# Spare products, merged state products and score strips in a hybrid RWKV-7 / HGRN2 step

## The edit

Three edits. (1) `spare(n)` issues n products of two constant tiles into a bank whose content nothing reads, at places of the last two RWKV passes where TensorE waits: 40 in pass LAST and 28 in the one after it. (2) The two sets of 64 products of the sequences' states with 16 columns each (`sample_rows`, once for the solve, once for the outputs) become one set of 64 with 32 columns; ScalarE takes both halves with two copies ahead of the solve, and half of the sequences' state update moves ahead of the mean. (3) In HGRN the diagonal and the four fine levels are computed only within four strips of 32 frames, in four different banks; VectorE collects them in a tile `near` of 32 columns a head, and four masked copies (`near_scores`) put the strips into the scores, which are cleared once.

```diff
@@ RWKV, ScalarE
-                    copy(flat(o_[:, :, :]), bank[:, 6, :]).then_inc(RT_out, 1)
+                    copy(bt[:, :, :].rearrange("p j (b c) -> p (j b) c", c=BLK), from_states(0)).then_inc(RT_out, 1)
+                    copy(o_[:, :, :].rearrange("p j (b c) -> p (j b) c", c=BLK), from_states(1)).then_inc(o_copied, 1)
...
-                if 0 <= c:
+                if 0 <= c < LAST:
                     take_o(c)
@@ RWKV, TensorE
-            def sample_rows(bk, which):
+            def sample_rows():
                 for b in range(NS):
                     for j in range(PAIRS):
                         for q in range(2):
-                            ins = mm(bank[half(q), bk, j * P + b * BLK:j * P + (b + 1) * BLK],
+                            at = j % 2 * 2 * P + b * 2 * BLK
+                            ins = mm(bank[half(q), 6 + j // 2, at:at + 2 * BLK].rearrange("p (w c) -> p w c", c=BLK),
                                      S_samples[half(q), b, j, :],
-                                     AR[half(q), LAST % 2, j, which, b * BLK:(b + 1) * BLK], start=True, stop=True)
-                return [ins]
+                                     AR[half(q), LAST % 2, j, :, b * BLK:(b + 1) * BLK], start=True, stop=True)
+                return ins
 
             def sample_solve():
...
-                sample_rows(6, 0)[0].then_inc(RT_mm, 1)
+                sample_rows().then_inc(RT_mm, 1)
+                spare(6)
                 pe.wait_ge(RT_out, 1)
+                pe.wait_ge(o_copied, NT)
                 for j in range(PAIRS):
-                    ins = turn(bank[:, 7, j * P:(j + 1) * P], o_[:, j, :], g.ident[:, :])
+                    ins = turn(bank[:, 7, j * P:(j + 1) * P], bt[:, j, :], g.ident[:, :])
                 ins.then_inc(RT_mm, 1)
+                spare(6)
                 pe.wait_ge(R_added, 2 * c + 2)
...
                 ins.then_inc(U_mm, 2)
+                spare(6)
                 pe.wait_ge(U_done, 2 * c + 2)
 
-            def sample_update():
+            def sample_update(parts):
                 c = LAST
                 pe.wait_ge(e_done, 2)
-                pe.wait_ge(o_done, NT)
-                for i in range(4):
+                if parts[-1] > 1:
+                    pe.wait_ge(o_done, NT)
+                for i in parts:
...
+            def spare(n, bk=0):
+                for _ in range(n):
+                    mm(bank[:, bk, 0:P], g.ones64[:, :], g.ident[:, :], start=True, stop=True)
...
                     sixteenth(t)
+                if t == LAST:
+                    spare(6)
                 if back:
                     state_rows(c, 1)
...
+                if t == LAST:
+                    spare(6)
                 if back:
                     solve(c, 1)
...
+                if t == LAST:
+                    spare(6)
                 if back:
                     update(c, 1)
...
                     outputs(c)
+                if c == LAST:
+                    sample_update((0, 1))
                 if mid and t < LAST:
                     turn_and_cross(t, 2, T4_done, S8_mm)
+                if t == LAST:
+                    spare(12)
                 if 0 <= c:
                     mean(c)
...
+                if t >= LAST:
+                    spare(10, 0 if t == LAST else 4)
                 if 0 <= c:
                     variance(c)
                 if c == LAST:
-                    sample_update()
+                    sample_update((2, 3))
@@ HGRN, VectorE
             def diagonal(t):
                 dve.wait_ge(gram0, t + 1)
                 if t:
-                    dve.wait_ge(o_mm, t)
-                tt(att, heads(4), bc(g.level_mask[:, 4, :], 1, HC), ALU.mult).then_inc(att0, 1)
+                    dve.wait_ge(att_done, t)
+                else:
+                    dve.wait_ge(near_set, 5)
+                tt(near, near_bank(4), bc(near_mask[:, 4, :], 1, HC), ALU.mult).then_inc(att0, 1)
...
             def scores(t, i):
                 dve.wait_ge(gram_mm, 4 * t + i + 1)
-                take(6 - 2 * (i % 2), g.level_mask[:, i, :]).then_inc(att_out, 1)
+                dve.wait_ge(att_out if i else att0, 4 * t + i if i else t + 1)
+                nc.vector.copy_predicated(near, bc(near_mask[:, i, :], 1, HC).bitcast(mybir.dt.uint32),
+                                          near_bank(NEAR_BANK[i])).then_inc(att_out, 1)
+
+            def near_scores(t):
+                dve.wait_ge(att_out, 4 * t + 4)
+                if t < LAST:
+                    dve.wait_ge(att_far, t + 1)
+                else:
+                    dve.wait_ge(cleared, 2)
+                for r in strips:
+                    ins = nc.vector.copy_predicated(att[r, :, r], bc(near_mask[r, 5, :], 1, HC).bitcast(mybir.dt.uint32),
+                                                    near[r, :, :])
+                ins.then_inc(att_done, 1)
@@ HGRN, TensorE
             def gram_of(t, i):
...
-                else:
-                    pe.wait_ge(att_out, 4 * t + i - 1)
                 for h in range(HC):
-                    ins = mm(bank[:, b + h // 4, h % 4 * P:(h % 4 + 1) * P], KQ[:, h, :], KQ[:, h, :], start=True, stop=True)
+                    for r in strips:
+                        ins = mm(near_bank(NEAR_BANK[i])[r, h, :], KQ[:, h, r], KQ[:, h, r], start=True, stop=True)
                 ins.then_inc(gram_mm, 1)
...
             def outputs(t):
-                pe.wait_ge(att_out, 4 * t + 4)
+                pe.wait_ge(att_done, t + 1)
                 pe.wait_ge(Qe_done, t + 1)
```

More of the change, by code:

```diff
@@ L1468, in rwkv_tiles, with from_states @@
         QS = [(q, s) for q in range(2) for s in range(2)]
+        def from_states(which):
+            return bank[:, 6:8, :].rearrange("p a c -> p (a c)").rearrange("p (x w c) -> p x w c", w=2, c=BLK)[:, :, which, :]
         @block.sync
@@ L2089, in outputs @@
                                          start=True, stop=True)
-                else:
-                    sample_rows(7, 1)[0].then_inc(OS_mm, 1)
-                    return
-                ins.then_inc(OS_mm, 1)
-            def sample_rows(bk, which):
+                    ins.then_inc(OS_mm, 1)
+            def sample_rows():
                 for b in range(NS):
@@ L2839 @@
 FINE = (8, 4, 2, 1)
+STRIP = 32
+NEAR_BANK = (6, 4, 7, 5)
 def hgrn(nc, g, A, out_p, out_s, following):
@@ L2866, in hgrn @@
         dec = small[:, 0:HC * NB].rearrange("p (h b) -> p h b", b=NB)
+        near = small[:, HC * NB:HC * NB + HC * STRIP].rearrange("p (h c) -> p h c", c=STRIP)
+        near_mask = small[:, HC * NB + HC * STRIP:HC * NB + HC * STRIP + 6 * STRIP].rearrange("p (i c) -> p i c", c=STRIP)
         sums_r, far, mask_e = g.decay_sums, g.far[:, :], g.row_half
@@ L2876, in hgrn @@
          H_mm, S_done, o_mm, o_done, osq_done, ss_mm, var1, rs_done, normed, out_done, Ve_done, seq_new,
-         Qodd_done, inter_mm, inter_out) = ph.sems(
+         Qodd_done, inter_mm, inter_out, near_set, att_done, cleared) = ph.sems(
             "loaded0 loaded1 late_in lf_low lfT lf_out vT v_out X_mm E_done "
             "krem_done dec_done Qe_done KQ_done kT k_out gram0 gram_far gram_mm att0 att_far att_out "
-            "H_mm S_done o_mm o_done osq_done ss_mm var1 rs_done normed out_done Ve_done seq_new Qodd_done inter_mm inter_out")
+            "H_mm S_done o_mm o_done osq_done ss_mm var1 rs_done normed out_done Ve_done seq_new Qodd_done inter_mm inter_out near_set att_done cleared")
         loaded = (loaded0, loaded1)
@@ L2908, in halves, with near_bank @@
             return v[:, :, 0, :], v[:, :, 1, :]
+        strips = [slice(i * STRIP, (i + 1) * STRIP) for i in range(P // STRIP)]
+        def near_bank(b):
+            return bank[:, b, 0:HC * STRIP].rearrange("p (h c) -> p h c", c=STRIP)
         Q_e = Qe, buffer_of(LAST, "rem")
@@ L3078, in level, with set_near_masks, clear @@
                 ins.then_inc(KQ_done, 1)
+            def set_near_masks():
+                for r in strips:
+                    ins = nc.vector.tensor_copy(near_mask[r, 0:5, :], g.level_mask[r, :, r])
+                ins.then_inc(near_set, 1)
+                dve.wait_ge(near_set, 1)
+                tt(near_mask[:, 5, :], near_mask[:, 0, :], near_mask[:, 1, :], ALU.add).then_inc(near_set, 1)
+                for i in range(2, 5):
+                    dve.wait_ge(near_set, i)
+                    tt(near_mask[:, 5, :], near_mask[:, 5, :], near_mask[:, i, :], ALU.add).then_inc(near_set, 1)
+            def clear():
+                nc.vector.memset(att, 0.0).then_inc(cleared, 1)
             def diagonal(t):
@@ L3093, in far_scores @@
                 dve.wait_ge(gram_far, 3 * t + 3)
-                dve.wait_ge(att0, t + 1)
+                dve.wait_ge(cleared, 1)
                 take(4, far).then_inc(att_far, 1)
@@ L3098, in scores @@
                 dve.wait_ge(gram_mm, 4 * t + i + 1)
-                dve.wait_ge(att_far if i == 0 and t < LAST else att0 if i == 0 else att_out,
```

(15 more changed lines are left out.)

## What the kernel has to compute

```python
def rwkv7_scan(r, decay, k, v, kk, a, s0):          # 8 heads x 64
    def step(s, inp):
        r_t, d_t, k_t, v_t, kk_t, a_t = inp
        sa = jnp.einsum('bhvk,bhk->bhv', s, -kk_t)
        s = (s * d_t[:, :, None, :] + sa[..., None] * (kk_t * a_t)[:, :, None, :]
             + v_t[..., None] * k_t[:, :, None, :])
        return s, jnp.einsum('bhvk,bhk->bhv', s, r_t)
...
def gla_chunked(q, k, v, log_f, s0, chunk):         # HGRN2, 8 heads x 128
    ...
    bcum = jnp.cumsum(log_f, axis=2)
    seg = bcum[:, :, :, None] - bcum[:, :, None, :]
    decay_ls = jnp.where(causal, jnp.exp(jnp.where(causal, seg, 0.0)), 0.0)
    att = jnp.einsum('bclhk,bcshk,bclshk->bchls', q, k, decay_ls)
    o_intra = jnp.einsum('bchls,bcshv->bclhv', att, v)
    ...
    o_inter = jnp.einsum('bclhk,bchkv->bclhv', q * jnp.exp(bcum), s_in)
    return (o_intra + o_inter).reshape(bsz, t, H_C, DV_C), s_last
```

## Where the time went without the edit

| what | value |
|---|---|
| median of the runs | 3936.75 us (3936.2 to 3937.7) |
| profiled execution | 3936.0 us, span 3934.3 us |
| TensorE busy | 3701.1 us (94%) |
| VectorE busy | 1999.7 us (51%) |
| ScalarE busy | 697.6 us (18%) |
| GpSimd busy | 945.0 us (24%) |
| RWKV tiles in the trace | about 574 to 948 us |
| HGRN tiles in the trace | about 2624 to 2935 us |

### Profiler output for the unedited kernel

How to read it: one execution, slowest core, us unless ns; L and a number is a source line. 1 busy time by engine, 2 the same in 40 slices (tenths; PEclk the granted TensorE clock), 3 DMA queues, 4 the chain that set the end, 5 groups by cost and what they waited for, 6 DMA issues and landing times. The chain is left out here.

```text
span 3934.3 us, 65961 instructions
## 1 busy us (share of the span) xinstructions
PE 3701.1 (94%) x28080; PEld 3507.8 (89%) x28080; DVE 1999.7 (51%) x2673; ACT 697.6 (18%) x1096; POOL 945.0 (24%) x769
## 2 busy tenths in 40 slices
PE   7999978887989999999999999989979999999998
PEld 6999967775669999999999999978869999999998
DVE  5543656663874543433435544347765534344345
ACT  2000125552640100000000232024430100000000
POOL 4222222110012323232222322220012322223221
PEclk8999989996999999999999999989989999999999
DMA  6455431103231111111111233222241111111111
GB/s 216 167 172 173 173 92 27 31 12 78 70 97 40 41 35 46 35 51 37 38 49 32 67 109 120 85 95 82 81 119 38 48 37 43 40 38 46 38 43 70
DMA packets 380178, 286.16 MB, mean 73 GB/s; under 512 B 18019, under 2 KB 361569, under 8 KB 373838
## 3 DMA queue, kind: packets, MB, share of 16 engines
q1 hardware_dynamic: 368640, 238.98, 20.5%
q10 hardware_dynamic: 11214, 44.33, 2.8%
q0 software_dynamic: 128, 0.00, 0.2%
HBM read 223.99 MB, written 59.29 MB: 72 GB/s over the span
## 5 line engine op out<-in xcount | busy, mean ns | idle before, releaser
L641 PE MATMUL ffn_acc<-hH,ffn_wH 128*128 128x384 f32 (+1 forms) x2112 | 716.3, 339 | 13.3 <-DVE hL L502 13.2
L641 PE MATMUL ffn_acc<-hL,ffn_wH 128*128 128x384 f32 (+1 forms) x2112 | 716.4, 339 | 0.0
L641 PE MATMUL ffn_acc<-hH,ffn_wL 128*128 128x384 f32 (+1 forms) x2112 | 493.3, 339 | 0.0
L609 POOL CAST ffn_wH<-raw 128x1024 fp32r<-128x1024 f32 (+2 forms) x164 | 142.1, 866 | 1171.8 <-PE ffn_acc L641 1171.8
L641 PEld LDWEIGHTS ffn_acc<-hH,ffn_wH 128*128 128x128 f32 x2112 | 397.9, 188 | 15.0 <-issue 13.6
L641 PEld LDWEIGHTS ffn_acc<-hL,ffn_wH 128*128 128x128 f32 x2112 | 398.4, 189 | 0.6
L641 PEld LDWEIGHTS ffn_acc<-hH,ffn_wL 128*128 128x128 f32 x2112 | 382.7, 189 | 0.0
L641 PE MATMUL ffn_acc<-ffn_uH,ffn_wH 128*128 128x384 f32 x1056 | 358.6, 340 | 7.6 <-POOL ffn_wL L611 7.6
L641 PE MATMUL ffn_acc<-ffn_uL,ffn_wH 128*128 128x384 f32 x1056 | 357.6, 339 | 0.0
L611 POOL TENSOR_TENSOR ffn_wL<-raw,ffn_wH 128x1024 fp32r<-128x1024 f32 (+2 forms) x164 | 317.6, 1937 | 13.1
L1239 ACT ACTIVATE ffn_gated<-ffn_gated 128x1152 f32<-128x1152 f32 x44 | 51.4, 1168 | 1473.4 <-DVE ffn_gated L542 1473.4
(11 more groups left out here) (578 smaller groups left out, 6720.8 us busy)
## 6 DMA issues: line engine op xcount, KB each, us to landing
in_ab_ada<-in_ada_w SPq DMA_DIRECT2D x40, 1024.0 KB, 5.0
raw<-in_w_gate SPq DMA_DIRECT2D x44, 512.0 KB, 3.8
raw<-in_w_up SPq DMA_DIRECT2D x44, 512.0 KB
pT<-in_ab_out ACTq DMA_DIRECT2D x34, 576.0 KB, 3.2
pT<-in_c_out ACTq DMA_DIRECT2D x32, 576.0 KB, 3.7
raw<-in_w_in_ab SPq DMA_DIRECT2D x34, 512.0 KB, 4.8
raw<-in_w_in_c SPq DMA_DIRECT2D x32, 512.0 KB, 4.1
hgrn_kqg<-pT SPq DMA_DIRECT2D x9, 1536.0 KB
```

The lines of the kernel that those rows point to most:

```text
L609: nc.gpsimd.tensor_copy(wH, raw).then_inc(self.hi_half[u], 1)
L641: ins = self.nc.tensor.matmul(self.acc[0:rows, u, c, 0:n], w[:, u, k, 0:rows], x[:, k, c * CH:c * CH + n], start=(k == 0 and w is self.wH ...
```

## A guess before measuring

The prediction took TensorE to bound both places where the change acts. It summed 16 us in RWKV, 27 us in eight HGRN tiles and 4 us in the last to 47 us, giving 3890 us, between 3872 and 3912.

## Measured

About level: a run takes 0.27% less time than it did.

| kernel | median, us | range | ratio to the kernel before |
|---|---|---|---|
| before | 3936.75 | 3934.94 to 3937.70, 7 runs | 1 |
| the whole change | 3925.16 | 3922.86 to 3929.76, 7 runs | 0.9973 [0.9963, 0.9982] |

The change makes the kernel 0.27% faster, 11.6 us where 47 were forecast. The profiled execution took 3929.8 us (span 3928.0 us), so its trace is 4.6 us slower than the median.

What follows compares the result with a forecast made beforehand.

Steps and rivals of the forecast that it cites:

- a gain of 47 us: Whole kernel: 16 us from the end of the RWKV phase, 27 us in eight HGRN tiles, 4 us in the last.
- the four masked copies: HGRN, before the output products: four masked copies of 0.4 us each, counted against the savings on score products and masking.
- its way to a slower time: HGRN: thinner products, longer wait lose full clock; a tile some 8 us longer, time near 3980 us; slower given 0.04.
- the term of 3.4 us a tile: HGRN chain: about 2.5 us saved before the outputs and 1 us after; 27 us in eight tiles, 4 in the last.
- The sizes of the pieces: HGRN in strips of 32: score products 0.75 to 1.4 us instead of 1.95, masking 0.4 us instead of 1.3.
- The RWKV part: Last two RWKV passes: spare products and one set of state products end the phase near 932 instead of 948 us.
- the walk along the chain: RWKV, 890 to 948 us: other TensorE work, some 40 us at half clock, takes half; copies and sums stay.
- TensorE bounds both places: Last two RWKV passes and HGRN: TensorE was taken as the bound wherever the change acts.
- the merged state products: RWKV: dropping the second set of state products saves 7.03 us on the path, for one extra copy of 0.6 us.
- full clock to the end: RWKV: if spare products hold the clock, TensorE work on the path from 890 to 948 us takes half the time.
- the clock stays at half to the end of the phase: Last two RWKV passes, kernel before: granted clock falls from 1.00 to 0.50 and stays there to the phase's end.

## Afterwards

### Why the prediction was wrong

**The main cause.** I forecast 3890 us from a gain of 47 us, 16 in RWKV and 31 in HGRN. The kernel took 3925 us, because the strips of HGRN gain nothing: with the strips taken back and the rest kept it took 3923.35 us, ratio 0.9967 [0.9955, 0.9980] to the kernel before, which can't be told from the 0.9973 [0.9963, 0.9982] of the whole change. The gain that the strips would have is real, and two new losses eat it: TensorE runs out of instructions in the middle of the strips, and its clock falls to half behind a wait that became longer. With both taken away (the tiles' loads cut, nine spare products in the wait) HGRN took 305.2 us, against 335.9 with the whole change and 331.1 before it. HGRN is taken here from its first load to the next phase, in the profiled runs:

| kernel | HGRN, us | tile to tile, us | clock, 2640 to 2870 us |
|---|---|---|---|
| before | 331.1 | 32.5 | 1.00 |
| whole change | 335.9 | 33.5 | 0.92 |
| whole change, spare products before the outputs | 324.7 | 31.9 | 0.96 |
| whole change, a tile's loads cut from 2.5 MB to 0.13 MB | 315.9 | 30.8 | 0.94 |
| whole change with both | 305.2 | 29.3 | 0.98 |
| before, loads cut | 331.2 | 32.5 | 1.00 |

**First loss: TensorE runs out of instructions while the next tile is loaded.** A fine level of the scores is now 32 products instead of 8, in 0.76 us instead of 1.95, so instructions are used up some ten times as fast (four times as many in 0.39 of the time). They come through a queue of the DMA engines, and at that moment the next tile's loads of 2.5 MB move 344 GB/s. TensorE then stands still in the middle of like products, up to 2.75 us at a time and 14.6 us in all, and behind two of the longer gaps the clock falls to 0.50 at once. With the loads cut to 0.13 MB the gaps shrink to 3.4 us and HGRN by 20.0 us; with the loads cut in the kernel before, nothing changes (331.2 against 331.1 us). So it is the loads together with the strips. The profile names no cause for the gaps, but its DMA records show it: the instruction queue moved 38 packets in the loop instead of 21, and each of the ten gaps ends 1.2 to 1.5 us after the end of one of them. The loads make that packet start late: the one of the longest gap began when TensorE was 228 instructions further on than with the loads cut. Three of the ten gaps, 2.8 us together, have next to no load beside them; whether an earlier delay carries over to them or the strips' many instructions alone cause them stays open. The Trainium skill (DMA: Bandwidth & Descriptors, Queues, rings and completion order) says that each DMA engine takes turns between the queues that have work, a packet at a time. This trace agrees as far as it goes: in the longest gap one packet of the instruction queue passed among 1814 of the queue that carries the loads. How much of the delay is such turns, no run here shows.

**Second loss: the wait before the outputs became longer, and the clock falls behind it.** The prediction priced the four masked copies that put the strips into the scores rightly (1.77 us measured for about 1.6), but not what comes after them. TensorE waits 2.34 instead of 1.42 us for the scores, the granted clock goes from 1.00 to 0.50, and the output products of a tile pass in 4.9 us instead of 3.2. Nine spare products in that wait keep the outputs at full clock (3.2 us again) and made the kernel 10.6 us faster than the whole change (3914.58 us, ratio to the kernel before 0.9944 [0.9927, 0.9961]). The prediction did name this as its way to a slower time, but as all or nothing: a whole tile at half clock, 8 us longer, in a kernel that would be slower, to which it gave 0.04. It came as a part of each tile, 1.6 us of its outputs, in all eight tiles of the prompt.

**The step that failed** is the term of 3.4 us a tile, 31 us in all, by which the chain of work of an HGRN tile was to become shorter. It added up shorter pieces as if TensorE kept its full clock between them and always had its instructions at hand; the sum put both at nothing, without a reason. Measured with the whole change, a tile takes 33.55 us instead of 32.48, so 1.1 us more. With both losses away a tile takes 29.3 us, 3.2 us less than before, and HGRN goes from 331.1 to 305.2, 26 us of the 31. The sizes of the pieces were right (0.76 us a level, forecast 0.75 to 1.4; masks 0.44, forecast 0.4); left out was what the thinner work does to the clock and to the instruction supply.

**The RWKV part** was forecast to gain 16 us at the end of its phase and gained 10.6 (12.1 up to the start of HGRN, and 13.6 by the medians of the kernel with the strips taken back). For TensorE itself the forecast was nearly right: its last product there ended 15.1 us earlier. What the walk along the chain left out is VectorE. Its last eight operations, 5.4 us of state update, ended 1.5 us behind TensorE's last product before, as they waited for TensorE in between, and end 5.9 us behind it now; the next phase waits for them. So "TensorE bounds both places" stopped being true when TensorE became faster. Without the spare products the phase ended 5.6 us earlier than before, where the merged state products were forecast to bring 6.4 (7.03 less 0.6). With them the clock stayed at 1.00 from 885 to 905 us, where it was 0.69 without, and the whole kernel was 7.6 us faster. The forecast also took full clock to the end, and that did not hold: the clock fell from about 908 us, after a wait of 1.1 us that has no spare products (the state products took 5.10 us, and 3.92 in a trace in which the clock held; the spare products behind them ran at half clock and ended 1.5 us too late), and again from about 932 us. The forecast's reading that the clock stays at half to the end of the phase in the kernel before is off by little: it was back at 1.00 for about 3 us near 898 us.

### What to carry to other kernels

When products become shorter, look at what stands around them as closely as at the products: how long the wait behind them becomes, and whether the clock held before only because TensorE was kept busy through it. Count instructions as well as microseconds: four times as many instructions in less than half the time need their own supply, and here a load that was issued at that point held it up; a load that is free in the old kernel need not be free in the new one. Where the profile shows a wait for nothing, look at what the instruction queue moved just then. When one engine is made faster at the end of a phase, see what the others still have to do there. And count out spare products at the clock that they will really have: nine that took 2.27 us at full clock fitted a wait of 2.34 us, while six at half clock ended 1.5 us too late.

### What the runs showed of the hardware

A wait of 1.42 us before the outputs left them at full clock in all eight tiles of the prompt (3.23 us each); one of 2.34 us, after the thinner products, was followed by 0.50 in all eight, and the clock came back to 1.00 before the outputs were done. But the same wait of 2.34 us was followed by 0.50 in only six of eight tiles when the loads were cut, and in seven of eight without the RWKV spare products. In RWKV the clock fell, at 889 us of the kernel before, in a pass that waits 0.7 to 1.2 us at a time, and the same RWKV code with spare products fell at 908 us in four traces and at 920 us in a fifth. So the length of one wait alone does not tell.

TensorE's instructions come in packets of 16 KB through a DMA queue, and TensorE stood still when one was late: all 38 gaps among the strip products, in the five traces that have strips, end 1.2 to 1.6 us after the end of such a packet.

Loads that cost nothing in one kernel (331.2 us with them cut, 331.1 without) cost 20.0 us in the other, with no wait for their data after the first tile in either. I had not expected TensorE to stand still for up to 2.75 us while all the data that it needs is there.
